# Second network of the block: both mixers' in-projections as three products of high and low fp32r parts, and the eight experts without a branch for each

**Trace summary.** The page is one execution under the profiler, slowest core; times in us unless marked ns, Lnnn a source line. Parts: engine busy times, 40 slices in busy tenths (PEclk is TensorE's granted clock), DMA queues, the critical chain, the costliest instruction groups (busy, mean ns, idle before and its releaser), DMA issues.

```text
span 2206.3 us, 33927 instructions
## 1 busy us (share of the span) xinstructions
PE 2069.2 (94%) x13852; PEld 1754.4 (80%) x13852; DVE 1341.5 (61%) x2065; ACT 1058.8 (48%) x1530; POOL 46.7 (2%) x73
## 2 busy tenths in 40 slices
PE   6899988899999998999999987999999999999998
PEld 4646778789998876999987676888787878888786
DVE  2432454346554023688831326989798988889896
ACT  3332441245443122444322215868686767777674
POOL 0000204100000000000000000000000000000000
PEclk7999999899999898999989988999999999999998
DMA  8511122268778331488862024989898989899892
GB/s 264 191 57 58 45 93 78 97 231 268 253 248 263 110 120 39 147 280 292 292 209 80 0 105 146 383 291 375 280 379 300 374 307 354 315 334 346 309 350 109
DMA packets 314777, 483.84 MB, mean 219 GB/s; under 512 B 15501, under 2 KB 203358, under 8 KB 314334
## 3 DMA queue, kind: packets, MB, share of 16 engines
q1 hardware_dynamic: 314252, 480.03, 63.1%
q10 hardware_dynamic: 338, 1.24, 0.1%
HBM read 480.18 MB, written 1.05 MB: 218 GB/s over the span
## 4 chain that ended last, share of the span: by engine, by line
PE 89%; DVE 6%; ACT 3%; issue 1%; DMA 1%; SPq 1%; ACTq 0%; DVEq 0%
PE bank L703 15%; PE bank L1356 11%; PE bank L1358 11%; PE bank L1357 11%; PE bank L1127 4%; PE bank L1130 4%; PE bank L1134 4%; PE bank L1248 3%; PE bank L1151 2%; PE bank L642 2%; PE bank L987 2%; PE bank L1155 2%; PE bank L1154 2%; PE bank L681 2%; PE bank L751 1%
## 5 line engine op out<-in xcount | busy, mean ns | idle before, releaser
L2598 DVE TENSOR_TENSOR ring_parts<-ring,ring_parts 128x1024 fp32r<-128x1024 f32 x480 | 583.2, 1224 | 92.1 <-ACT ring_parts L1940 56.2
L1940 ACT ACTIVATE ring_parts<-ring 128x1024 fp32r<-128x1024 f32 x480 | 508.7, 1061 | 183.6 <-PE bank L1358 183.1
L703 PE MATMUL bank<-arena,ring 128*128 128x256 f32 (+1 forms) x1360 | 347.3, 414 | 7.1 <-ACT arena L1611 4.2
L703 PEld LDWEIGHTS bank<-arena,ring 128*128 128x128 f32 x1360 | 262.6, 196 | 80.1 <-issue 43.7
L1356 PE MATMUL bank<-ring_parts,xg_parts 128*128 128x512 f32 (+1 forms) x768 | 296.0, 385 | 27.3 <-DVE ring_parts L2598 12.9
L1358 PE MATMUL bank<-ring_parts,xg_parts 128*128 128x512 f32 (+1 forms) x768 | 289.2, 377 | 0.0
L1357 PE MATMUL bank<-ring_parts,xg_parts 128*128 128x512 f32 (+1 forms) x768 | 288.9, 376 | 0.0
L1130 PE MATMUL bank<-act_parts,ring_parts 128*128 128x256 f32 x704 | 201.1, 286 | 0.0
L1356 PEld LDWEIGHTS bank<-ring_parts,xg_parts 128*128 128x128 f32 x768 | 146.8, 191 | 55.3 <-issue 25.8
L1358 PEld LDWEIGHTS bank<-ring_parts,xg_parts 128*128 128x128 f32 x768 | 146.8, 191 | 26.5
L1357 PEld LDWEIGHTS bank<-ring_parts,xg_parts 128*128 128x128 f32 x768 | 146.8, 191 | 24.8
(11 more groups left out here) (357 smaller groups left out, 3467.3 us busy)
## 6 DMA issues: line engine op xcount, KB each, us to landing
ring<-in_moe_w_up_dram SPq DMA_DIRECT2D x176, 512.0 KB, 5.8
ring<-in_moe_w_gate_dram SPq DMA_DIRECT2D x152, 512.0 KB, 5.4
ring<-in_moe_w_down_dram SPq DMA_DIRECT2D x152, 512.0 KB, 5.6
ring<-in_ada_w_dram SPq DMA_DIRECT2D x48, 1024.0 KB, 5.6
ring<-in_w_in_dram SPq DMA_DIRECT2D x39, 1024.0 KB, 6.3
ring<-in_w_mod_dram SPq DMA_DIRECT2D x24, 1024.0 KB, 5.3
ring<-in_w_up_dram SPq DMA_DIRECT2D x22, 1024.0 KB, 5.2
ring<-in_w_out_dram SPq DMA_DIRECT2D x12, 1024.0 KB, 5.1
```

Of the source, the lines that this page charges most:

```text
L703: ins = mm(bank[:, 0:width], w[:, k, j * P:(j + 1) * P], h[:, k, 0:width], start=k == 0, stop=k == KT - 1)
L1940: F(wH[n % AHEAD], raw[n % HALVES], ACT.Copy).then_inc(wh_ready, 1)
L2598: V.tensor_tensor(wL[n % AHEAD], raw[n % HALVES], wH[n % AHEAD], ALU.subtract).then_inc(wl_ready, 1)
```

**Starting point.**

| | before |
|---|---|
| median of 3 runs | 2208.31 us (2206.4 to 2208.75) |
| profiled execution, its time | 2208.13 us |
| profiled execution, span | 2206.3 us |
| PE busy | 2069.2 us (94%) |
| PEld busy | 1754.4 us (80%) |
| DVE busy | 1341.5 us (61%) |
| ACT busy | 1058.8 us (48%) |
| mean granted clock of TensorE | 0.953 |
| chain that ended last, by engine | PE 89%, DVE 6%, ACT 3%, issue 1%, DMA 1% |
| GB/s moved in the last 15 of 40 slices of 55 us | 146 383 291 375 280 379 300 374 307 354 315 334 346 309 350 (109 in the very last) |

**Task.**

```python
def hybrid_mixer_2(h, w_in, w_out, att_out_g, ret_out_g):     # once in each of two layers
    proj = h @ w_in                                           # (256,1024) @ (1024,3584)
    q_a, k_a, v_a, q_r, k_r, v_r, g_r = jnp.split(proj, [...], axis=-1)
    ...                                                       # attention on the first three,
                                                              # retention on the other four
def moe_ffn(h, w_router, w_gate, w_up, w_down):               # in the second layer
    top_logits, top_idx = lax.top_k(logits, 2)                # 8 experts, 2 for each token
    ...                                                       # tokens sorted into blocks of 128
    def expert_block(args):
        xg, e = args
        return swiglu(xg, w_gate[e], w_up[e], w_down[e])      # d_ff 2816
    ...
def swiglu(x, w_gate, w_up, w_down):
    return (jax.nn.silu(x @ w_gate) * (x @ w_up)) @ w_down
```

**Change tried.** It does two separate things. The in-projections of both mixers use the three products of high and low parts: ScalarE writes the high halves of unit u to one of three buffers (in_hi), two units ahead of TensorE, VectorE puts the low halves in place of the raw weights, and the normalised activations get a high part (h2H, ScalarE) and a low part (h2L, VectorE). That is 28 half-unit splits for each mixer on each of the two engines, the first four inside the norm, the others after the copies and attention stages. And the eight experts run one after the other with no branch, always with the narrow body on each expert's first 128 tokens; behind them one branch on the largest count either ends the kernel or runs the same eight experts again for tokens beyond 128. The wide body is gone.

```diff
+        with nc.sbuf_tensor("before_mix", [P, RING * KT * UW], F32), nc.sbuf_tensor("mix_parts_a", [P, 2, KT * UW], F32R) as mix_a, \
+                nc.sbuf_tensor("between_mix", [P, 11776], F32), nc.sbuf_tensor("mix_parts_b", [P, 3, KT * UW], F32R) as mix_b:
...
+        h2L = mix_a[:, 0, :].rearrange("p (k n) -> p k n", k=KT)
+        h2H = mix_b[:, 1, :].rearrange("p (k n) -> p k n", k=KT)
+        in_hi = [mix_b[:, 0, :], mix_a[:, 1, :], mix_b[:, 2, :]]
+        INU = 14
...
         AHEAD = 6
+        FETCH = 5
+        PASSES = (range(NE), range(NE, 2 * NE))
...
+        def in_halves(kind, u0, i):
+
+            if kind == "rr":
+                return ()
+            if kind[0] == "v":
+                a, n = 2 * (u0 + i) + 4, 2
+            else:
+                a, n = 2 * u0 + i + 4, 1
+            return range(a, min(a + n, 2 * INU))
...
-                new.append(n0)
-                w_in = lambda u: unit(("in2", l, u)).rearrange("p (k n) -> p k n", k=KT)
+
+                def parts(u):
+                    return (in_hi[u % 3].rearrange("p (k n) -> p k n", k=KT),
+                            ring_parts[:, slot[order["in2", l, u]], :].rearrange("p (k n) -> p k n", k=KT))
 
                 def features(kind, u0, i):
 
-                    proj((l, kind, i), w_in(u0 + i // 2), i % 2, h2, T)
-                    if i % 2:
+                    u, j = u0 + i // 2, i % 2
+                    hi, lo = parts(u)
+                    js = slice(j * P, (j + 1) * P)
+                    bank = A.take(pe, (l, kind, i))
+                    o = bank[:, 0:T]
+                    done = 2 * (INU * l + u)
+                    if u == 0 and j == 0:
+                        for k in range(KT):
+                            if k % 4 == 0:
+                                pe.wait_ge(in_hi_ready, done + k // 4 + 1)
+                            pe.wait_ge(h2H_ready, KT * l + k + 1)
+                            ins = mm(o, hi[:, k, js], h2H[:, k, :], start=k == 0, stop=False)
+                            if k == 0:
+                                pay(ins)
+                        for k in range(KT):
+                            if k % 4 == 0:
+                                pe.wait_ge(in_lo_ready, done + k // 4 + 1)
+                            mm(o, lo[:, k, js], h2H[:, k, :], start=False, stop=False)
+                        for k in range(KT):
+                            pe.wait_ge(norm_out, norms[n0]["first"] + k + 1)
+                            ins = mm(o, hi[:, k, js], h2L[:, k, :], start=False, stop=k == KT - 1)
+                    else:
+                        for k in range(KT):
+                            if j == 0 and k % 4 == 0:
+                                pe.wait_ge(in_lo_ready, done + k // 4 + 1)
+                            ins = mm(o, hi[:, k, js], h2H[:, k, :], start=k == 0, stop=False)
+                            if k == 0:
+                                pay(ins)
+                            mm(o, lo[:, k, js], h2H[:, k, :], start=False, stop=False)
+                            ins = mm(o, hi[:, k, js], h2L[:, k, :], start=False, stop=k == KT - 1)
+                    if j:
                         owe()
+                    A.done((l, kind, i), ins)
 
                 def tokens(kind, u0, half):
 
-                    w = w_in(u0 + half)
+                    u = u0 + half
+                    hi, lo = parts(u)
                     bank = A.take(pe, (l, kind, half))
                     for tt in range(TT):
+                        o, ts = bank[:, tt * UW:(tt + 1) * UW], slice(tt * P, (tt + 1) * P)
                         for k in range(KT):
-                            ins = mm(bank[:, tt * UW:(tt + 1) * UW], h2[:, k, tt * P:(tt + 1) * P], w[:, k, :],
-                                     start=k == 0, stop=k == KT - 1)
+                            if tt == 0 and k % 4 == 0:
+                                pe.wait_ge(in_lo_ready, 2 * (INU * l + u) + k // 4 + 1)
+                            ins = mm(o, h2H[:, k, ts], hi[:, k, :], start=k == 0, stop=False)
                             if tt == 0 and k == 0:
                                 pay(ins)
+                            mm(o, h2H[:, k, ts], lo[:, k, :], start=False, stop=False)
+                            ins = mm(o, h2L[:, k, ts], hi[:, k, :], start=False, stop=k == KT - 1)
                     owe()
                     A.done((l, kind, half), ins)
...
-            def expert(e, wide):
-
-                tiles = 2 if wide else 1
+            def expert(q, more):
...
-                if wide:
-                    pe.wait_ge(xl_ready, 2 * e + 2)
-                    if e:
-                        pe.wait_ge(summed, 4 * (e - 1))
-                    for part in range(2):
-                        gather(e, part, banks[6 + part], 1).then_inc(wide_pe, 1)
...
                 up("g", 0)
-                if e:
+                if q % NE:
                     for p in range(2):
-                        spread_pair(e - 1, p)
...
-            for e in range(NE):
-                count = pe.value_load(cnt_i[0:1, e:e + 1], min_val=0, max_val=T)
-                with pe.If(count > NARROW):
-                    expert(e, True)
-                with pe.Else():
-                    expert(e, False)
-                pe.nop()
...
+            def passes(which):
+
+                q0 = PASSES[which][0]
+                if q0:
+                    pe.wait_ge(summed, 4 * q0)
+                gather(q0, 0, banks[3])
+                gather(q0, 1, banks[6])
+                for q in PASSES[which]:
+                    expert(q, q < PASSES[which][-1])
+                for p in range(4):
+                    spread_pair(PASSES[which][-1], p)
+
...
+            most = pe.value_load(cnt_i[0:1, 0:1], min_val=0, max_val=T)
+            passes(0)
+            with pe.If(most < NARROW + 1):
+                final()
+            with pe.Else():
+                passes(1)
+                final()
+            pe.nop()
...
+            def in_high(l, i):
+
+                u = i // 2
+                n = order["in2", l, u]
+                if i % 2 == 0 and u >= 3:
+                    act.wait_ge(unit_used, order["in2", l, u - 3] + 1)
+                act.wait_ge(landed[slot[n]], 16 * turn[n])
+                a = slice((i % 2) * HW, (i % 2 + 1) * HW)
+                F(in_hi[u % 3][:, a], ring[:, slot[n], a], ACT.Copy).then_inc(in_hi_ready, 1)
...
+                if n in (5, 8):
+                    in_high((n - 5) // 3, 0)
...
+                if n in (5, 8):
+                    in_high((n - 5) // 3, 1)
                 shift(n)
+                if n in (5, 8):
+                    in_high((n - 5) // 3, 2)
+                    in_high((n - 5) // 3, 3)
...
+                        elif n in (5, 8):
+                            F(h2H[:, k, :], y, ACT.Identity, bias=N["shift"][:, k:k + 1]).then_inc(h2H_ready, 1)
...
-                for kind, m in (("qa", 4), ("ka", 4), ("va", 2)):
+                for kind, m, u0 in (("qa", 4, 0), ("ka", 4, 2), ("va", 2, 4)):
                     for i in range(m):
                         copy_out(kind, i)
+                        for n in in_halves(kind, u0, i):
+                            in_high(l, n)
...
                     if kind != "rr":
                         copy_out(kind, j)
                     stage(i)
+                    for n in in_halves(kind, u0, j):
+                        in_high(l, n)
...
+            def fetch(n):
+
+                act.wait_ge(wl_ready, n - HALVES + 1)
+                ap = piece_of(n)
+                act.dma_start(raw[n % HALVES].rearrange("p (a b) -> p a b", a=ap.shape[1]), ap).then_inc(raw_landed[n % HALVES], 16)
...
+            most = act.value_load(cnt_i[0:1, 0:1], min_val=0, max_val=T)
+            passes(0)
+            with act.If(most < NARROW + 1):
+                norm(11)
+            with act.Else():
+                passes(1)
+                norm(11)
...
+            def in_low(l, i):
+
+                dve.wait_ge(in_hi_ready, 2 * INU * l + i + 1)
+                sl, a = slot[order["in2", l, i // 2]], slice((i % 2) * HW, (i % 2 + 1) * HW)
+                V.tensor_tensor(ring_parts[:, sl, a], ring[:, sl, a], in_hi[i // 2 % 3][:, a], ALU.subtract).then_inc(in_lo_ready, 1)
...
+                if mixer is not None:
+                    in_low(mixer, 0)
...
+                if mixer is not None:
+                    in_low(mixer, 1)
+                    for k in range(KT):
+                        dve.wait_ge(h2H_ready, KT * mixer + k + 1)
+                        V.scalar_tensor_tensor(out=h2L[:, k, :], in0=N["dst"][:, k, :], scalar=N["shift"][:, k:k + 1],
+                                               in1=h2H[:, k, :], op0=ALU.add, op1=ALU.subtract).then_inc(norm_out, 1)
+                    in_low(mixer, 2)
+                    in_low(mixer, 3)
...
+                for kind, m, u0 in (("qa", 4, 0), ("ka", 4, 2), ("va", 2, 4)):
+                    for i in range(m):
```

(171 more changed lines are left out.)

197 lines of the change are left out of this document (57 added, 140 removed).

**Forecast.** The prediction took TensorE to bound the kernel in both in-projections and experts. It summed 2208 - 40 (in-projections) - 35 (boundaries) + 3 (end branch) = 2136 us, and predicted 2137 us, range 2118 to 2160 us.

**Outcome.** Run time went down by 2.4%.

| | before | after |
|---|---|---|
| median | 2207.36 us (2204.7 to 2208.75, 4 runs) | 2154.56 us (2146.43 to 2157.85, 4 runs) |
| ratio | | 0.9757 (95%: 0.9726 to 0.9787) |
| profiled execution, time and span | 2208.13, 2206.3 us | 2146.43, 2144.5 us |
| PE, DVE, ACT busy | 2069.2, 1341.5, 1058.8 us | 2029.1, 1412.8, 1111.0 us |
| mean granted clock | 0.953 | 0.955 |

A forecast was written before the change was run, and what follows sets the result against it.

The forecast's parts named there:

- TensorE bounds both places: In-projections and experts: TensorE busy without a gap through the in-projection's interleaved part, and alone standing still between experts.
- The DMA queues did not take over: Experts: DMA queues carried 383 GB/s in one slice and would need about 350, so should not become the bound.
- the boundaries, 35 us forecast: Between experts: TensorE idles 3.1 us, then slower products cost about 2 us; seven boundaries at 5 us save 35 us.
- loading the count and branching: Between experts: the forecast's cause for TensorE's 3.1 us gap, as the next expert's first pieces are already split.
- the branch at the end: Kernel end: the one branch, now on the path of the last sums, costs some 3 us back.
- the in-projections, 40 us forecast: Both mixers: 0.78 us less for each of 28 tiles' worth, 22 us a mixer; after the start, twice 20 us.
- the start gives back about 2 us a mixer: In-projection start: first tile waits for one low weight half and eight low activation parts, made serially by VectorE; about 2 us.
- the splits stay off the path: In-projections: splits cost 1.22 us VectorE, 1.06 us ScalarE each; both engines busy only 16 to 17 of 73 us.
- The rival named in the prediction: In-projections: splits in series with TensorE, 56 halves at 2.28 us, 128 us against 79 won, about 2257 us; slower 0.03.

**Why the time came out between the forecast and the upper end of its range.**

**The cause of the gain.** Two separate things made the kernel 53 us faster. The experts no longer jump: before, TensorE stopped 2.4 to 3.7 us at each of seven boundaries between experts and then took 0.43 instead of 0.23 us for each of a few products more; without this the experts took 32.1 us less in the trace. What cost that was the distance of the jump, not the branch: with TensorE alone branching for each expert past a single nop the experts' period stayed at 99.77 us (2159.2 us in all), and past a second copy of the body it was 105.0 us (2190.5 us), against 104.2 us in the kernel before. And the in-projections' three fp32r products take less of TensorE than the plain fp32 products: 29.4 us over both mixers in the trace. With only the in-projections changed the ratio was 0.9891, with only the experts changed 0.9862, and with both 0.9757, close to the product of the two, 0.9755.

**Right: TensorE bounds both places.** In the interleaved stretch of the second mixer it was busy 65.00 of 65.00 us after the change, as 73 of 73 before, and over 700 us of the experts it was busy 700.00 us after and 677.30 us before. The DMA queues did not take over, as forecast, with the 350 GB/s that it asked of them: they moved 348 GB/s there. But the DMA engines were busy for 0.98 of that time, so little room is left there before a further gain meets them (an estimate).

**Right in size: the boundaries, 35 us forecast.** Measured 32.1 us, 4.6 us a boundary instead of 5. The reading of the gap as TensorE's own was right too: in the kernel in which TensorE alone jumped past a second body, and ScalarE and VectorE ran straight through, each boundary had its gap, of 2.5 to 3.6 us. Its ground, loading the count and branching, was wrong: past a nop both cost nothing.

The chain of the kernel before seems to name another cause, a split of ScalarE and VectorE inside the gap:

```profile
1455.04 1.07 ACT ring_parts L1940
...
1456.13 1.24 DVE ring_parts L2598
1457.37 0.73 issue
```

The forecast set it aside, since the next expert's first pieces were split already, and that was right: in the changed kernel VectorE ends the same splits 2.4 us behind the next expert's first product.

**Wrong, by 3 us: the branch at the end.** The forecast took 3 us for it; the chain after has no wait at the branch, and the stretch from the last spread products to the end is 23.6 us before and after, and 23.3 to 24.8 us in every other trace without a far jump there. With the two sides exchanged, so that the taken one is reached past the second pass, the stretch was 27.0 us in a single run, and VectorE stood 2.2 us at the branch waiting for nothing. So 3 us is about what a far jump costs there, and this one is near.

**Wrong in size: the in-projections, 40 us forecast, 29 us in the trace.** This is the step that failed, by 11 us. The forecast set 3.65 us for a plain tile against 24 times 0.12 us, 2.87 us, for the new one, and won 0.78 us for each of 28 tiles' worth. But the 3.65 us hold a step over. The same tile in the kernel before, at full clock, costs less without it (chain of waits: start us, us, what; 64 records are 32 plain products):

```profile
1160.98 13.81 PE bank L1248 x64
1174.80 3.45 PE bank L703 x16
...
1182.31 0.63 PE bank L751 x2
1182.94 3.65 PE bank L703 x16
1186.59 0.41 PE bank L751 x2
1187.01 0.26 PE bank L759
1187.27 3.46 PE bank L703 x16
```

```profile
1186.52 0.48 PE L751 MATMUL bank<-arena 64*128 64x128 f32 x2
1186.94 0.33 PE L759 MATMUL bank<-con,arena 128*128 128x128 f32 x1
```

13.81 us for 32 products are 3.45 us for 8. The other 0.2 us come with the change from the attention's products to the tile's, where the two differ in the shape that the trace gives: behind L751, of shape 64*128, the tile reads 3.65 us, and behind L759, of the tile's own shape 128*128, it reads 3.46 us. They come in the changed kernel too, where the first product of a tile reads 0.32 us and each of the other 23 reads 0.12 us: 3.07 us. So like has to be set against like, 3.45 against 2.88 or 3.65 against 3.07, and a tile wins 0.57 us. 28 tiles' worth are 16 us a mixer, not 22.

The Trainium skill, in FP8 and Floating Point Precision, section TensorE Precision Notes, says that a true fp32 product takes four passes through the array. The trace is in line with it: a product of 256 columns takes 0.43 us, 3.6 times the 0.12 us of an fp32r product. By four passes against three (an estimate from that page) a tile would drop by a quarter; it dropped from 3.45 to 2.88 us, by a sixth.

**Right: the start gives back about 2 us a mixer.** From its first product to the first attention product the second mixer took 47.2 us before and 41.5 us after, 5.7 us less, where the 13 tiles' worth ahead of the first attention stage (12 for q, k and v, since each v unit counts for two, and one more) would be 7.4 us at 0.57 us: 1.7 us. They lie in the first tile, whose three products run as three groups behind the norm:

```profile
1116.48 3.29 PE bank L1280 x8
1119.77 1.71 PE bank L1286 x8
1121.48 1.94 PE bank L1289 x8
```

The first group goes at the pace of ScalarE's high parts, eight in 3.30 us; the second and third at 0.21 and 0.24 us a product, at a granted clock of 0.52 over the tile. The wait that the forecast named is there as well: VectorE ends the eighth low part of the activations at 1122.84 us, and the tile ends at 1123.41 us.

**Right in outcome, wrong in its ground: the splits stay off the path.** The forecast argued from busy time, 16 to 17 of 73 us. That does not say it: the splits stand in one loop with the softmax, each engine taking them in order. With each split done at twice its cost, 2.3 us more in a turn of one tile and one attention stage, a turn took 6.3 us instead of 4.3 to 4.4 us and the kernel went to 2205.6 us, all of the gain but 0.2% gone. Taking the added 2.3 us off that turn leaves 4.0 us, an estimate, 0.3 to 0.4 us below TensorE's own. The rival named in the prediction, splits in series with TensorE, was by this estimate that close to being the case.

**The sum.** With the terms as the traces have them, 29.4 and 32.1 us won and nothing back at the end, 2208 us become 2146.5 us, the time of the profiled execution (2146.43 us). The forecast's sum lies 10 us lower: 11 us are the in-projections, while the 3 us too much at the boundaries and the 3 us too much for the branch at the end cancel, and that is luck. The median lies another 8 us higher, and the traces show no term of the forecast behind that.

**What stays open.** The trace's two differences add up to 61.5 us, the ratios to 54 us. The profiled execution was the fastest of the changed kernel's four, at a mean granted clock of 0.955; the other three took 2152.47 to 2157.85 us at 0.949 to 0.951. The profiled execution before was not the fastest of its own, so the traces overstate the gain. Identical code ahead of the first mixer took 724.3 us in the profile before, 730.3 us with only the experts changed and 726.0 us with both, so single executions differ by several us ahead of anything the change touches. Why they do, and why the granted clock differs between executions of one kernel, was not tried.

**What to carry to other kernels.**

Price a branch by what the taken jump passes over on each engine, and put the side that is taken directly behind the branch. When two instruction streams are compared, take both durations with or both without the step over from the neighbour's products. A chain that names a split inside a gap does not yet show that the gap is the split's: look whether the same split stands ahead of the next product where the gap is gone. And before work is added to an engine with much idle time, follow the loop in which it stands: the room is the difference of the loop and the bound engine's turn, not the idle share.

**What the runs showed of the hardware that was not expected.**

A jump past a long body stopped TensorE 2.4 to 3.7 us at the seven boundaries of the kernel before, 2.5 to 3.6 us where TensorE alone jumped, and VectorE 2.2 us in the one jump at the end; past a nop it stopped TensorE not at all. With eight long jumps added 132 packets of 16 KB were loaded by the first instruction queue, 116 without, two for each jump. The Trainium skill, in Runtime: NRT & Kernel Launch, section Instruction fetch mechanics, says that instructions are fetched ahead in sequence only, in blocks of 16 KB, and that a taken branch to a block outside the two at hand waits for its load. The packets and the gaps agree with it, and the gaps are what it costs here.

The clock makes the gap dearer. The windows of the kernel before ahead of the first boundary and across it (length; PE, PEld, DVE, ACT, POOL busy; granted clock; DMA share; GB/s):

```profile
1440.00:1455.00 15.00, 14.95 (x95) 13.06 (x93) 11.93 (x14) 10.40 (x13) 0.00 (x0) 1.00 0.94 329
1455.00:1470.00 15.00, 11.90 (x46) 9.72 (x47) 9.18 (x10) 7.33 (x8) 0.00 (x0) 0.89 0.69 217
```

After 3.1 us without work the mean granted clock of 15 us is 0.89, and single products read 0.43 instead of 0.23 us, as at 1.2 instead of 2.4 GHz. Of the 4.6 us of a boundary some 1.5 us are this (an estimate: the seven gaps are 3.1 us long in the mean).
